# SyncE issues the decay rows, mixing products come later, VectorE makes the low parts of the late weight units

**Trace summary.** The page is one execution under the profiler, slowest core; times in us unless marked ns, Lnnn a source line. Parts: engine busy times, 40 slices in busy tenths (PEclk is TensorE's granted clock), DMA queues, the critical chain, the costliest instruction groups (busy, mean ns, idle before and its releaser), DMA issues.

```text
span 901.3 us, 13089 instructions; the slowest of 8 cores (892.0 to 901.3 us)
## 1 busy us (share of the span) xinstructions
PE 861.4 (96%) x4732; PEld 735.0 (82%) x4732; DVE 587.5 (65%) x1074; ACT 516.3 (57%) x771; POOL 420.0 (47%) x518
## 2 busy tenths in 40 slices
PE   5899999999999999999989899999999998999994
PEld 4678888778888888888878889988888998999883
DVE  4669988548967757967679659658855935422127
ACT  6586656466646675646464664555466445344573
POOL 2547861001310001310136428716842887899994
PEclk9999999999999999999999999999999999999998
DMA  8764638865447555444544543573463344665551
GB/s 237 261 214 140 187 97 259 255 232 184 142 140 267 187 201 187 140 140 151 161 146 141 191 149 120 167 248 115 151 224 122 123 139 153 204 213 180 178 180 47
DMA packets 50896, 157.15 MB, mean 174 GB/s; under 512 B 4848, under 2 KB 13456, under 8 KB 50832
## 3 DMA queue, kind: packets, MB, share of 16 engines
q1 hardware_dynamic: 40160, 144.74, 49.4%
q10 hardware_dynamic: 10672, 11.57, 4.3%
HBM read 144.72 MB, written 11.57 MB: 173 GB/s over the span
## 4 chain that ended last, share of the span: by engine, by line
PE 74%; DMA 9%; ACT 5%; DVE 5%; POOL 3%; issue 3%; ACTq 1%; SPq 1%; DVEq 0%
PE bank L1403 22%; PE bank L1405 21%; PE bank L1404 21%; DMA lo_scratch<-w_lo 4%; POOL w_lo L722 3%; PE bank L1547 3%; DMA w_raw<-in_units 2%; DMA xrows<-in_x 2%; PE bank L1581 1%; PE bank L1608 1%; DVE sg L1376 1%; ACTq L901 1%; DMA xin<-in_x 1%; ACT w_hi L768 1%; ACT junk L751 1%
## 5 line engine op out<-in xcount | busy, mean ns | idle before, releaser
L722 POOL TENSOR_TENSOR w_lo<-w_raw,w_hi 128x256 fp32r<-128x256 f32 x456 | 373.0, 855 | 232.6 <-ACT w_hi L768 232.3
L1403 PE MATMUL bank<-h_hi,w_hi 128*128 128x512 f32 (+2 forms) x920 | 337.4, 367 | 3.3 <-ACT conv_out L857 1.7
L1405 PE MATMUL bank<-h_hi,w_lo 128*128 128x512 f32 (+2 forms) x920 | 329.4, 358 | 0.0
L1404 PE MATMUL bank<-h_lo,w_hi 128*128 128x512 f32 (+2 forms) x920 | 329.0, 358 | 0.0
L1403 PEld LDWEIGHTS bank<-h_hi,w_hi 128*128 128x128 f32 x920 | 174.6, 190 | 28.8 <-ACT conv_out L857 2.9
L1405 PEld LDWEIGHTS bank<-h_hi,w_lo 128*128 128x128 f32 x920 | 174.3, 189 | 25.9
L1404 PEld LDWEIGHTS bank<-h_lo,w_hi 128*128 128x128 f32 x920 | 174.8, 190 | 22.5
L1163 DVE SCALAR_TENSOR_TENSOR conv_out<-cbuf,par,conv_out 128x512 f32<-128x512 f32 x160 | 127.2, 795 | 69.6 <-ACT conv_out L857 64.5
L768 ACT ACTIVATE w_hi<-w_raw 128x1024 fp32r<-128x1024 f32 x114 | 120.1, 1058 | 77.9 <-DMA w_raw<-in_units 75.7
L731 POOL TENSOR_TENSOR h_lo<-xch,h_hi 128x256 fp32r<-128x256 f32 x48 | 42.7, 909 | 235.4 <-ACT h_hi L803 235.4
L863 ACT ACTIVATE conv_out<-conv_out,par 128x512 f32<-128x512 f32 x80 | 57.8, 722 | 84.2 <-DVE conv_out L1167 83.8
(11 more groups left out here) (235 smaller groups left out, 1232.0 us busy)
## 6 DMA issues: line engine op xcount, KB each, us to landing
w_raw<-in_units SPq DMA_DIRECT2D x114, 512.0 KB, 4.1
w_again<-in_units SPq DMA_DIRECT2D x60, 512.0 KB, 3.9
w_lo<-lo_scratch SPq DMA_DIRECT2D x60, 512.0 KB, 5.0
lo_scratch<-w_lo SPq DMA_DIRECT2D x20, 512.0 KB, 5.4
xch<-in_x_channels SPq DMA_DIRECT2D x12, 512.0 KB, 10.4
xrows<-in_x ACTq DMA_DIRECT2D x12, 512.0 KB, 7.0
m<-acs_scratch ACTq DMA_DIRECT2D x8, 512.0 KB, 7.3
xin<-in_x SPq DMA_DIRECT2D x4, 512.0 KB, 7.0
```

Source lines behind the costliest of these rows:

```text
L722: last = pool.tensor_tensor(w_lo[s][:, part], w_raw[s][:, part], w_hi[s][:, part].bitcast(F32), ALU.subtract)
L1403: pe.matmul(dst, lh, rh, start=start, stop=False)
L1404: pe.matmul(dst, lh, rl, start=False, stop=False)
L1405: return pe.matmul(dst, ll, rh, start=False, stop=stop)
```

**Timings so far.**

| | before |
|---|---|
| time, median of 3 runs | 906.57 us (905.24 to 906.71) |
| profiled execution: its own time | 903.08 us |
| its span (slowest of 8 cores) | 901.3 us (others from 892.0) |
| TensorE matmul busy | 861.4 us, 96% |
| VectorE busy | 587.5 us, 65% |
| ScalarE busy | 516.3 us, 57% |
| GpSimd busy | 420.0 us, 47% |

**Computes.**

```python
h = rms_norm(x, norm_g)
z, xbc, dt_raw, u, z_pool, g_a, g_b = split(h @ w_in)
xbc = silu(causal_depthwise_conv(xbc, conv_w, conv_b))      # 4 taps
x_ssm, B, C = split(xbc)
# chunks of 128 tokens, 4 groups of 8 heads; acs = cumsum(dt * a_neg) in a chunk
m = (C @ B^T)[..., None] * exp(where(tril, acs[l] - acs[s], -inf))   # decay
y = m @ (x * dt) + (C @ state_before) * exp(acs)
y_a = rms_norm((y + x * d_skip) * silu(z))                  # per group
pooled = trailing_mean(u, 2/4/8/16 tokens per group) - u
y_b = (pooled @ mix_w + mix_b) * scale * silu(z_pool)       # the mixing product
merged = sigmoid(g_a) * (y_a @ w_branch_a) + sigmoid(g_b) * (y_b @ w_branch_b)
x = x + merged @ w_out
x = x + sigmoid(rms_norm(x) @ w_gate) * (p @ w_up)
out = rms_norm(x)
```

**Patch.** The DMAs of the decay rows move from ScalarE's queue to SyncE's, and rows 0 and 1 are issued at other stages. In group 0 the subtractions on the rows (seg) and their exponentials come later. The mixing product of a group moves from behind tile B to behind tile 0 of the next group, the transposes of y (y_tr) from tile 1 to tile 2, and the last mixing product from behind gb 0 to behind ga 1. From unit ga 0 on VectorE makes w_lo, in one instruction of 1024 columns, with a semaphore of its own.

```diff
--- before.py
+++ after.py
@@ -143,13 +143,14 @@
     for g in range(GROUPS):
         tile = {t: ("project", LAST, g, t) for t in ("B", "C") + X_TILES}
         if g == 0:
-            put(tile["B"], ("rows", 0), ("rows", 1))
-            put(tile["C"], ("seg", 0, 0))
-            put(tile[1], ("seg", 0, 1))
-            put(tile[2], *[("seg_exp", 0, c) for c in range(OC)])
+            put(tile[3], ("rows", 0))
+            put(("z", 0, 1), ("rows", 1))
+            put(tile[1], ("seg", 0, 0))
+            put(tile[2], ("seg", 0, 1))
+            put(tile[3], *[("seg_exp", 0, c) for c in range(OC)])
         else:
-            put(tile["B"], ("mix", g - 1))
-            put(tile[1], ("y_tr", g - 1))
+            put(tile[0], ("mix", g - 1))
+            put(tile[2], ("y_tr", g - 1))
         if g + 1 < GROUPS:
             if g:
                 put(tile["C"], ("rows", g + 1))
@@ -165,7 +166,7 @@
         put(("zp", g, 1), ("y", g, 1))
         put(("u", g, 0), ("y_root", g))
         put(("u", g, 1), ("y_scale", g))
-    put(("gb", 0), ("mix", last))
+    put(("ga", 1), ("mix", last))
     put(("a", last, 3), ("merge", 0))
     for j in range(1, KT):
         put(("wb", j), ("merge", j))
@@ -262,6 +263,11 @@
     return "w_out" if kind == "wo" else "w_ple_gate", 2 * k * P, 2 * P, 512 * h, 512
 
 
+def late(k):
+
+    return k >= UNIT["ga", 0]
+
+
 TURNS_A = [s for s in SCHEDULE if s[0] in TURN_A]
 TURNS_B = [s for s in SCHEDULE if s[0] in TURN_B]
 BANK = {s: n % 2 for n, s in enumerate(TURNS_A)}
@@ -470,7 +476,8 @@
         out_done = semaphore("out_done")
 
         consts = semaphore("consts")
-        w_ready = sig("w_ready", [u for u in UNITS if not again(u)])
+        w_ready = sig("w_ready", [u for u in UNITS if not again(u) and not late(UNIT[u])])
+        w_ready_late = sig("w_ready_late", [u for u in UNITS if late(UNIT[u])])
         x_lo = sig("x_lo", stages("x_parts"))
         first_gain = sig("first_gain", [(c,) for c in range(OC)])
 
@@ -674,6 +681,17 @@
                         k = c * KT // NC
                         some = slice(k, k + KT // NC)
                         sp.dma_start(xch[:, some], x_channels[b - 1, :, some]).then_inc(x_in[c].sem, 16)
+                elif kind == "rows":
+
+                    g, = args
+                    if g == 0:
+                        sp.wait_ge(acs_out, 16)
+                    if g >= 2:
+                        sp.wait_ge(y_diag_psum.sem, y_diag_psum.at(g - 2, OC - 1))
+                    for c in range(OC):
+                        src = acs_dram[g * HG:(g + 1) * HG, chunk(c)]
+                        sp.dma_start(m[g % 2][:, c], src.partition_broadcast(P))\
+                            .then_inc(rows_in[g % 2].sem, 16)
                 elif kind == "x2_load":
 
                     sp.wait_ge(unit_done.sem, unit_done.at("a", GROUPS - 1, 0))
@@ -713,7 +731,7 @@
                 if kind == "split":
 
                     k, = args
-                    if again(UNITS[k]):
+                    if again(UNITS[k]) or late(k):
                         continue
                     s = k % RING
                     pool.wait_ge(w_hi_done.sem, w_hi_done.at(*UNITS[k]))
@@ -890,16 +908,6 @@
                                    bank[BANK[stage]][:, 0:OC * P], ACT.Copy).then_inc(cbs_full.sem, 1)
 
 
-                elif kind == "rows":
-                    g, = args
-                    if g == 0:
-                        act.wait_ge(acs_out, 16)
-                    if g >= 2:
-                        act.wait_ge(y_diag_psum.sem, y_diag_psum.at(g - 2, OC - 1))
-                    for c in range(OC):
-                        src = acs_dram[g * HG:(g + 1) * HG, chunk(c)]
-                        act.dma_start(m[g % 2][:, c], src.partition_broadcast(P))\
-                            .then_inc(rows_in[g % 2].sem, 16)
                 elif kind == "seg_exp":
                     g, c = args
                     act.wait_ge(seg_full.sem, seg_full.at(g, c))
@@ -1051,7 +1059,16 @@
 
             for stage in SCHEDULE:
                 kind, args = stage[0], stage[1:]
-                if kind == "wdt":
+                if kind == "split":
+
+                    k, = args
+                    if not late(k):
+                        continue
+                    s = k % RING
+                    dve.wait_ge(w_hi_done.sem, w_hi_done.at(*UNITS[k]))
+                    dve.tensor_tensor(w_lo[s][:], w_raw[s][:], w_hi[s][:].bitcast(F32), ALU.subtract)\
+                        .then_inc(w_ready_late.sem, 1)
+                elif kind == "wdt":
                     dve.wait_ge(heads_in, 32)
                     dve.tensor_copy(wdt[:, KT, 0], wdt_raw[:, 0])
                     dve.tensor_copy(wdt[:, KT, 1], wdt_raw[:, 0])
@@ -1415,7 +1432,8 @@
                     pe.wait_ge(w_hi_done.sem, w_hi_done.at(*stage))
                     pe.wait_ge(lo.sem, lo.at(*stage))
                 else:
-                    pe.wait_ge(w_ready.sem, w_ready.at(*stage))
+                    ready = w_ready_late if late(UNIT[stage]) else w_ready
+                    pe.wait_ge(ready.sem, ready.at(*stage))
                 return unit_parts(stage, n)
 
             def channel_major(stage, dst, hi_lo, cols, ready=None):
```

**After the run.** Run time went down by 1.4%.

The kernel with the change takes 894.1 us against 905.9 us before, medians of five runs each; the ratio is 0.9864, interval 0.9847 to 0.9882. The profiled execution took 892.8 us and its slowest core spans 891.1 us (901.3 before).

A forecast was written before the change was run, and what follows sets the result against it. The prediction took TensorE to bound the kernel, busy 861.4 of 901.3 us. Its terms, 4.5 + 3.5 + 2.5 + 1.5 = 12 us off 906.6, gave 894.6, predicted as 895 us, range 889 to 902.

The forecast's parts named there:

- Mixing products: First three groups: behind tile 0, tile C and tile 0 fill TensorE's gap before the mixing product; about 4.5 us gained.
- Decay rows: ScalarE's queue holds 9.04 us over three rows, TensorE then waits 3.3 us; SyncE can take them, 3.5 us gained.
- Last group: Mixing product moved in the last group: the first gate's sigmoid comes late as well, so no gain counted.
- Low parts: After 784.91 us, VectorE's estimated 1.4 us a unit replaces GpSimd's 3.11: 2.5 us over gate units; perhaps 1.5 at TensorE's end.
- The rival: Rows hold SyncE, weight loads come late, TensorE waits about 4 us in each of four groups: about 911 us; slower 0.07.

**Why the prediction was right, and where its steps missed.**

The time of 894.1 us lies 0.9 us from the 895 that was predicted, and inside the range. The main cause of the gain is that VectorE, not GpSimd, makes the low parts of the last 46 units: with only that part put back the kernel took 902.2 us, 8.1 us more. Close behind is the later place of the mixing products of groups 0 to 2, and of the transposes of y with them: with only that put back it took 901.2 us, 7.1 us more. The intervals of these two overlap; by stretches of the median core's trace, before against after, they are 8.0 and 4.2 us. Of the four terms one failed and two were too small, and a loss in the last group was left out.

- **Mixing products, predicted 4.5 us.** TensorE stood still ahead of each product until VectorE had the pooled data ready. Moved behind two more tiles, the product no longer waits: from group 0's product of the decayed matrix with x (the first y_diag) to group 3's (the last) the kernel needs 234.6 instead of 238.8 us. That 4.2 us is the term as predicted. Put back alone in the new kernel it costs 7.1 us, more than it had cost before: on the slowest core the three waits came to 7.3 us, against 4.6 before, and TensorE's clock fell behind eight of the 24 waits on all cores, against four before. So the parts' prices do not simply add up.
- **Decay rows, predicted 3.5 us, measured 0.5 us, which is not to be told from nothing.** This is the step that failed: that TensorE's wait of 3.3 us behind ScalarE's queue, held for 9.04 us, would be won in full. The hold and the wait are real and went away, and came back (10.24 and 4.5 us) when ScalarE issued the rows again at their old stages, but that kernel took 894.6 us, against 894.1 with the change. Two things eat the gain. First, the wait is large only on some cores: up to the first y_diag the eight cores needed 53.5 to 57.3 us before and all need 54.3 now, so the fastest lose 0.8 and the slowest win 3.0. Second, part of the win is given back at once. From the product C with B to the first y_diag it takes 30.6 instead of 28.8 us, as the exponentials now come one tile later and their table loads stand ahead of a silu that TensorE waits for; this wait is 1.2 of the 1.8 us, and there was none there before. The chain of waits after the change shows it:

```profile
475.06 2.01 ACT m L914 x2
477.07 0.72 ACT w_hi L786
...
478.04 1.28 ACT L881
...
479.33 0.73 ACT conv_out L881
...
480.20 0.63 PE bank L1565 x4
```

  The 1.28 us is ScalarE's table load. The Trainium skill, "ScalarE: Activation LUTs", What ACT_TABLE_LOAD costs, gives about 1283 ns for one; this trace agrees. With the rows back on ScalarE two later stretches were also shorter, by 0.9 and 2.0 us in the median; the 2.0 us hang on when TensorE's clock falls (next point), which differs between cores of one kernel.
- **Last group, counted as nothing, cost 4.3 us** (31.6 to 35.9 us from group 3's y_diag to the transposes of its y). The prediction saw that the first gate's sigmoid comes late there and did not follow what the last mixing product had done for it: behind gb 0 it filled the wait for that sigmoid. Behind ga 1 the wait is empty. With only the product back behind gb 0 the stretch is 32.5 us, on all eight cores. Besides, VectorE's first low parts stand ahead of the y and pooling steps in its queue and make them wait for ScalarE's w_hi, 4.07 us at the first; with GpSimd making these three as well, the stretch is 31.7 us and the kernel took 891.2 us. The empty wait alone costs 1.4 us: one core of the changed kernel has 33.9 us. TensorE's clock makes it dearer on the others, up to 36.6 us. On the slowest core it was at 2.4 GHz until TensorE idled for 2.4 and 2.8 us, and then fell to 1.2 GHz; a matmul of 256 columns took 0.21 us of the chain there, and 0.12 us behind the same sigmoid before (chain after, chain before):

```profile
750.66 0.39 ACT sga L982
751.10 0.58 PE bank L1420
751.68 0.21 PE bank L1421
751.89 0.21 PE bank L1422
```

```profile
757.23 0.39 ACT sga L974
...
757.67 0.39 PE bank L1403
758.06 0.12 PE bank L1404
758.17 0.12 PE bank L1405
```

  The Trainium skill, "TensorE: Matmul & The Clock Gate", Part 1, has an idle array drop to half its clock; the rows agree: granted 0.83 of full speed from 740 to 760 us with the change, and 1.00 on all eight cores with both the product and the three units put back. Where a wait follows the fall, the slow matmuls cost nothing: on the core with 33.9 us the clock fell behind the first wait, and the second shrank from 2.8 to 1.3 us.
- **Low parts, predicted 4 us (2.5 over the gate units, 1.5 at the end), measured about 8.** The mechanism was right, and the size at the end much too small. From the last y_tr to the transposes of x2 (x after the branches are added) it takes 86.3 instead of 90.2 us, 3.9 less: GpSimd's 3.11 us a unit set the pace, and VectorE needs 1.22 us. With GpSimd making the low parts again in the new kernel it takes 88.9 us, 2.6 more, so the 2.5 us that were predicted are near what GpSimd's pace is worth there. Most of the other 1.3 us probably stand at the head of that chain, in a VectorE product of 128x256 beside GpSimd's subtractions: it took about 3.0 us on all cores before, 1.7 to 1.9 us on six of the eight in that run, and 0.42 us with the change. Before, it ended 0.3 us after GpSimd's row of eleven pieces (VectorE's and GpSimd's timelines before):

```profile
779.59 3.05 DVE L1337 TENSOR_TENSOR sga<-sga,a_acc 128x256 f32<-128x256 f32 x1
...
774.65 7.71 POOL L722 TENSOR_TENSOR w_lo<-w_raw,w_hi 128x256 fp32r<-128x256 f32 x11
```

  At the end 4.1 us came, 1.6 before TensorE's end and 2.5 behind it. One VectorE product with both inputs in SBUF had taken 7.49 us beside GpSimd's subtractions and takes 0.69 us now, as the row below of VectorE's timeline after shows, and on the slowest core the closing chain had hung behind it:

```profile
873.19 0.69 DVE L1393 TENSOR_TENSOR sg<-sg,up 128x512 f32<-128x512 f32 x1 [0.78 <-ACT sg L1021]
```

  The hold of 7 us is not the whole price, though. On two of the eight cores before, the same product took only 1.1 us, GpSimd's row of subtractions took 18.5 instead of 16.8 us, and from the transposes of x2 to the end these cores needed 46.7 us, where the held ones needed 47.5; they need 43.4 to 44.6 us now.
- **The rival did not come.** The strongest way to a slower kernel, weight loads held up behind the rows in SyncE's queue, would have shown as waits for w_hi; the two pairs of rows took 1.06 and 1.26 us to issue, and no such wait is in the trace. Nor had ScalarE been held in each group before: only where four of these DMAs followed each other, for groups 0 and 1. The pairs for groups 2 and 3 took it about 1 us each.

So the near hit is partly luck. By the median core's stretches, rows 3.0 us too high, the last group 4.3 us too good and the low parts 4 us too low leave 8.6 us of the 12 predicted. The slowest core, which sets the time, won 10.2 us (901.3 to 891.1); it had lost the most to the decay rows, 57.3 us up to the first y_diag, and won 3.0 of it.

**What to carry to other kernels.**

Before moving a filler out of a place where it seems to wait, look at what the engine does next: if that waits for something else, the filler was covering it, and an uncovered wait can also cost the clock: here, after one of 2.4 us and a second of up to 2.8 us, the clock had fallen on all eight cores, and after one of 2.4 us on five. When work goes to an engine with an in-order queue, check not its load but what will stand behind each new wait. And a unit of work shifted away from an engine frees also those that shared a path with it: look for single instructions many times longer than their shape should take.

**What the runs showed of the hardware.**

A VectorE instruction with two SBUF inputs can be held not for one GpSimd instruction but for a whole row of them. The product of 128x512, 0.69 us alone, took 7.49 us before and 7.33 us with GpSimd's subtractions back, and ended within 0.6 us of the end of GpSimd's row of 24 pieces both times (GpSimd's timeline before; the product ends at 886.38 us):

```profile
869.05 16.77 POOL L722 TENSOR_TENSOR w_lo<-w_raw,w_hi 128x256 fp32r<-128x256 f32 x24 [1.49 <-ACT w_hi L768]
```

It is not always so: on two cores of each of these kernels the product got through in about 1.1 us beside such a row. What decides between the two is not shown. The Trainium skill, "SBUF — State Buffer", Who interferes with whom, says such an instruction contends with a GpSimd instruction that reads SBUF, through a shared read interface. The trace agrees, and shows a hold that can be ten times the length of one GpSimd piece (about 0.7 us).

How long a broadcast DMA of 512 KB holds the queue that issues it went with its place in a row, on one and the same engine. Of the four that ScalarE issued in a row before, the first two took 0.40 and 0.60 us and the next two 3.97 and 4.41 us. A pair on ScalarE's own queue later in the same trace took 1.05 us, about what SyncE's pairs take (1.06 and 1.26 us):

```profile
522.39 1.05 ACTq L901 DMA_DIRECT2D m<-acs_scratch  x2
```

What the third and fourth wait for is not shown, and the pairs were not tried on ScalarE at the new stages.
